# Prompt attention: value products with V as the stationary operand, two heads on two column halves

**Profile.** How to read it: one execution, slowest core, us unless ns; L and a number is a source line. 1 busy time by engine, 2 the same in 40 slices (tenths; PEclk the granted TensorE clock), 3 DMA queues, 4 the chain that set the end, 5 groups by cost and what they waited for, 6 DMA issues and landing times. The chain is left out here.

```text
span 5561.9 us, 70010 instructions
## 1 busy us (share of the span) xinstructions
PE 4637.1 (83%) x26224; PEld 3770.5 (68%) x26224; DVE 2542.9 (46%) x5251; ACT 1958.2 (35%) x3332; POOL 352.4 (6%) x531
## 2 busy tenths in 40 slices
PE   7769939999873788777862688979999999899999
PEld 7658838888762566555641356768888888687877
DVE  4889626777554444888406422332222221212233
ACT  3666713333332444676635222221111111101143
POOL 1011130000000000000020000100000000000000
PEclk9889959999986578776886788989999999999999
DMA  5243230000002110000030134431111111534311
GB/s 181 92 131 95 68 57 16 14 13 16 7 8 73 37 31 20 10 3 3 5 113 0 76 122 135 151 107 33 46 46 46 31 46 39 195 114 157 100 68 62
DMA packets 338391, 357.05 MB, mean 64 GB/s; under 512 B 146843, under 2 KB 283785, under 8 KB 331785
## 3 DMA queue, kind: packets, MB, share of 16 engines
q1 hardware_dynamic: 292537, 180.39, 12.1%
q0 software_dynamic: 45648, 173.92, 9.1%
HBM read 233.18 MB, written 122.19 MB: 64 GB/s over the span
## 5 line engine op out<-in xcount | busy, mean ns | idle before, releaser
L1094 PE MATMUL fu_ps<-fu_h_hi,fu_w_lo 128*128 128x512 f32 (+1 forms) x1760 | 654.8, 372 | 39.0 <-DVE fu_h_lo L1151 31.5
L1095 PE MATMUL fu_ps<-fu_h_lo,fu_w_hi 128*128 128x512 f32 (+1 forms) x1760 | 653.3, 371 | 0.0
L1096 PE MATMUL fu_ps<-fu_h_hi,fu_w_hi 128*128 128x512 f32 (+1 forms) x1760 | 651.7, 371 | 0.2 <-issue 0.2
L2983 PE MATMUL ap_ps<-ap_V,ap_PT 128*128 128x64 f32 x2176 | 369.2, 326 | 107.7 <-ACT ap_PT L3111 107.3
L1334 PE MATMUL fd_ps<-fd_w_lo,fd_a_hi 128*128 128x512 f32 (+1 forms) x1088 | 427.5, 393 | 23.0 <-DVE fd_w_lo L1465 18.5
L2983 PEld LDWEIGHTS ap_ps<-ap_V,ap_PT 128*128 128x128 f32 x2176 | 336.7, 236 | 158.1 <-ACT ap_PT L3111 158.0
L1335 PE MATMUL fd_ps<-fd_w_hi,fd_a_lo 128*128 128x512 f32 (+1 forms) x1088 | 425.3, 391 | 0.0
L1336 PE MATMUL fd_ps<-fd_w_hi,fd_a_hi 128*128 128x512 f32 (+1 forms) x1088 | 425.0, 391 | 0.0
L1094 PEld LDWEIGHTS fu_ps<-fu_h_hi,fu_w_lo 128*128 128x128 f32 x1760 | 336.7, 191 | 99.3 <-issue 41.0
L1095 PEld LDWEIGHTS fu_ps<-fu_h_lo,fu_w_hi 128*128 128x128 f32 x1760 | 336.8, 191 | 56.6
L1096 PEld LDWEIGHTS fu_ps<-fu_h_hi,fu_w_hi 128*128 128x128 f32 x1760 | 336.4, 191 | 57.1
(11 more groups left out here) (594 smaller groups left out, 9101.2 us busy)
## 6 DMA issues: line engine op xcount, KB each, us to landing
fd_x<-x SPq DMA_DIRECT2D x48, 512.0 KB, 4.6
aT<-fu_gate POOLq DMA_DIRECT2D x22, 1056.0 KB, 8.0
fu_w_raw<-in_ffn_up SPq DMA_DIRECT2D x44, 512.0 KB, 5.3
fd_a<-aT SPq DMA_DIRECT2D x32, 704.0 KB, 4.9
x<-fd_x POOLq DMA_DIRECT2D x32, 512.0 KB, 3.0
fd_w_raw<-in_ffn_down SPq DMA_DIRECT2D x10, 1024.0 KB, 12.2
zT<-pi_zc POOLq DMA_DIRECT2D x44, 212.0 KB, 2.2
za<-pi_za POOLq DMA_DIRECT2D x16, 546.0 KB, 3.2
```

The lines of the kernel that those rows point to most:

```text
L1094: pe.matmul(out, wl, hh, start=(k == 0), stop=False)
L1095: pe.matmul(out, wh, hl, start=False, stop=False)
L1096: mm = pe.matmul(out, wh, hh, start=False, stop=(k == KD - 1))
L2983: return pe.matmul(out, lhsT, rhs, start=start, stop=stop, skip_group_check=True)
```

**Starting point.**

- time, median of three runs: 5547.61 us
- the profiled execution's own time: 5563.85 us
- its span: 5561.9 us
- TensorE busy over the span: 4637.1 us (83%)
- VectorE busy: 2542.9 us (46%)
- ScalarE busy: 1958.2 us (35%)

**Computes.**

```python
_, sel = lax.top_k(score, top_k)                 # 256 keys per query
...
logits = jnp.einsum('btngd,btknd->btngk', qg, k_sel, ...) * (HD_A ** -0.5) + bias
logits = jnp.where(valid[:, :, None, None, :], logits, -jnp.inf)
p = jax.nn.softmax(logits, axis=-1).astype(v_sel.dtype)
o = jnp.einsum('btngk,btknd->btngd', p, v_sel)
```

**Modification.** The value products are turned round: V's 64 columns are the stationary operand, the turned weights the moving one (128 columns), and the two heads of a pair write the lower and the upper 64 partitions of the same PSUM columns. The output tile is so built transposed. It is divided by the sums of the weights in that layout: VectorE spreads the reciprocals of the sums over 64 columns (`shares`), TensorE turns that tile, ScalarE copies it (`shares_T`), and VectorE multiplies. The copies of the turned weights get four buffers in place of two; a pair's work is spread over its two slots as a list of `P` and `V` steps for both heads, and both exponentials of a pair come at the end of the pair before. The store of an output tile becomes four transfers.

```diff
-        PT = sb("PT", [P, 2, 512])
-        o_sb = sb("o", [P, NH, D])
+        PT = sb("PT", [P, 4, 512])
+        shares = sb("shares", [P, NH, D])
+        shares_T = sb("shares_T", [P, 512])
...
-        def pv_order(a):
...
+        def attend_order(a, h):
             n = len(groups(a))
+            first, then = {1: ("P0", "V0"), 2: ("P0 P1 V0", "V1"), 3: ("P0 P1 V0", "P2 V1 V2"), 4: ("P0 P1 V0 P2 V1", "P3 V2 V3")}[n]
+            return [(x[0], int(x[1])) for x in (then if h % 2 else first).split()]
+
+        def turned_groups(a, h):
+            return [g for kind, g in attend_order(a, h) if kind == "P"]
...
-        def copies_between(a, tests):
...
+        def copies_between(a, h, tests):
+            some = 1 if len(turned_groups(a, h)) > 1 else 0
+            return list(tests)[:some], list(tests)[some:]
...
-                    pool.wait_ge(*act_s.at(f"o{i - 3}", 0))
-                    pool.dma_start(t["oT"][4:8, :, (i - 3) * P:(i - 2) * P].rearrange("b p t -> p b t"), oT_sb[:, :, :]).then_inc(o_st, 16)
+                    pool.wait_ge(*vec_s.at(f"on{i - 3}", 0))
+                    for x in range(2):
+                        for two in range(2):
+                            pool.dma_start(t["oT"][4 + 2 * x:6 + 2 * x, two * D:(two + 1) * D, (i - 3) * P:(i - 2) * P].rearrange("b d t -> d b t"),
+                                           oT_sb[64 * x:64 * x + 64, two::2, :]).then_inc(o_st, 16)
...
             def attend(a, h):
-                for kind, g in pv_order(a):
-                    name = f"{kind}{a}_{h}_{g}"
+                p = h // 2
+                for kind, g in attend_order(a, h):
                     if kind == "P":
-                        b, before = p_ring[name]
-                        if before:
-                            act("e" + before[1:])
-                        act(f"E{a}_{h}")
-                        for x, k in enumerate(groups(a)[g]):
-                            mm = pe.transpose(pb[4 + b][:, x * P:(x + 1) * P], lg[:, h, k * P:(k + 1) * P], ident)
-                    else:
-                        b, _ = p_ring[f"P{a}_{h}_{g}"]
-                        act(f"e{a}_{h}_{g}")
-                        for x, k in enumerate(groups(a)[g]):
-                            mm = mul(pb[6][:, HEADS[h] * D:(HEADS[h] + 1) * D], PT[:, b, x * P:(x + 1) * P], V[:, k, 64 * (h % 2):64 * (h % 2) + 64], k == 0, k == a)
-                    mm.then_inc(*pe_s.step(name))
-
-            def turn_outputs(a):
-                vec(f"on{a}")
+                        for head in (2 * p, 2 * p + 1):
+                            name = f"P{a}_{head}_{g}"
+                            b, before = p_ring[name]
+                            if before:
+                                act("e" + before[1:])
+                            act(f"E{a}_{head}")
+                            for x, k in enumerate(groups(a)[g]):
+                                mm = pe.transpose(pb[4 + b][:, x * P:(x + 1) * P], lg[:, head, k * P:(k + 1) * P], ident)
+                            mm.then_inc(*pe_s.step(name))
+                    else:
+                        if p == 0 and g == 0 and a:
+                            vec(f"on{a - 1}")
+                        for head in (2 * p, 2 * p + 1):
+                            act(f"e{a}_{head}_{g}")
+                        for x, k in enumerate(groups(a)[g]):
+                            for q in range(2):
+                                turned = PT[:, t_ring[f"P{a}_{2 * p + q}_{g}"][0], x * P:(x + 1) * P]
+                                mm = mul(pb[6][64 * q:64 * q + 64, p * P:(p + 1) * P], V[:, k, 64 * q:64 * q + 64], turned, k == 0, k == a)
+                        mm.then_inc(*pe_s.step(f"V{a}_{p}_{g}"))
+
+            def turn_shares(a):
+                vec(f"rb{a}")
+                if a + 3 < QT:
+                    act(f"k{a + 3}")
                 for b in range(4):
-                    mm = pe.transpose(pb[7][:, b * P:(b + 1) * P], o_sb[:, 2 * b:2 * b + 2, :].rearrange("p h d -> p (h d)"), ident)
+                    mm = pe.transpose(pb[7][:, b * P:(b + 1) * P], shares[:, 2 * b:2 * b + 2, :].rearrange("p h d -> p (h d)"), ident)
                 mm.then_inc(*pe_s.step(f"oT{a}"))
...
# ScalarE
+                    between, tests = copies_between(a, h, scalar_tests(i, h))
+                    for k, g in enumerate(turned_groups(a, h)):
+                        for head in (h - h % 2, h - h % 2 + 1):
+                            name = f"P{a}_{head}_{g}"
+                            pe(name)
+                            slot, before = t_ring[name]
+                            if before:
+                                pe(valued(before))
+                            m = len(groups(a)[g]) * P
+                            act.activation(PT[:, slot, 0:m], pb[4 + p_ring[name][0]][:, 0:m], ACT.Copy).then_inc(*act_s.step(f"e{a}_{head}_{g}"))
+                        if k == 0:
+                            scalar_search(between)
...
                 if a is not None and h % 2 and ahead(a, h)[0] < QT:
-                    exponentials(ahead(a, h)[0], 2 * ahead(a, h)[1])
+                    for x in range(2):
+                        exponentials(ahead(a, h)[0], 2 * ahead(a, h)[1] + x)
+                if a is not None and h == NH - 1:
+                    pe(f"oT{a}")
+                    if a:
+                        vec(f"on{a - 1}")
+                    act.activation(shares_T[:, :], pb[7][:, :], ACT.Copy).then_inc(*act_s.step(f"r{a}"))
...
# VectorE
+            def take_shares(a):
                 act(f"E{a}_{NH - 1}")
                 dve.reciprocal(tot[:, a % 2, :], tot[:, a % 2, :]).then_inc(*vec_s.step(f"rc{a}"))
                 own(f"rc{a}")
...
+                dve.tensor_copy(shares[:, :, :], heads(tot[:, a % 2, :])).then_inc(*vec_s.step(f"rb{a}"))
+
+            def outputs(a):
+                pe(f"V{a}_{NH // 2 - 1}_{len(groups(a)) - 1}")
+                act(f"r{a}")
...
+                dve.tensor_tensor(oT_sb[:, :, :].rearrange("p b t -> p (b t)"), pb[6][:, :], shares_T[:, :], ALU.mult).then_inc(*vec_s.step(f"on{a}"))
```

More of the change, by code:

```diff
@@ L2864, in attention_prompt @@
                     vec_n += reduce_names(0, 0, 0)
-                    act_n += ["E0_0"]
+                    act_n += ["E0_0", "E0_1"]
                 a2, pair = ahead(a, h)
@@ L2868, in attention_prompt @@
                     pe_n += logit_names(a2, pair, h % 2)
+                pe_n += [f"{k}{a}_{h - h % 2 + x}_{g}" if k == "P" else f"V{a}_{h // 2}_{g}" for k, g in attend_order(a, h) for x in range(2 if k == "P" else 1)]
+                pe_n += [f"oT{a}"] if h == NH - 1 else []
+                for k, g in enumerate(turned_groups(a, h)):
+                    act_n += [f"e{a}_{h - h % 2 + x}_{g}" for x in range(2)] + (scalar_test_names(copies_between(a, h, scalar_tests(i, h))[0]) if k == 0 else [])
                 if h == 0 and a:
[L2870 to L2876, removed]
+                    vec_n += [f"on{a - 1}"]
+                if h == NH - 1:
+                    vec_n += [f"rc{a}", f"rb{a}"]
                 vec_n += vector_test_names(i, vector_tests(i, h)[:1])
@@ L2882, in attention_prompt @@
                     pe_n += logit_names(a2, pair, 1 - h % 2)
-            late = scalar_test_names(copies_between(a, scalar_tests(i, h))[1] if a is not None else scalar_tests(i, h))
+            late = scalar_test_names(copies_between(a, h, scalar_tests(i, h))[1] if a is not None else scalar_tests(i, h))
             if a is not None and h % 2 and ahead(a, h)[0] < QT:
-                late += [f"E{ahead(a, h)[0]}_{2 * ahead(a, h)[1]}"]
+                late += [f"E{ahead(a, h)[0]}_{2 * ahead(a, h)[1] + x}" for x in range(2)]
+            if a is not None and h == NH - 1:
+                late += [f"r{a}"]
             if n is None:
@@ L2907, in attention_prompt @@
                 vec_n += {NH - 4: [f"{k}{i - 1}" for k in CLOSE], NH - 3: [f"{k}{i - 1}" for k in PICK]}.get(h, [])
-        pe_n += [f"oT{QT - 1}"]
-        act_n += [f"o{QT - 1}"]
-        vec_n += [f"rc{QT - 1}", f"on{QT - 1}"]
+        vec_n += [f"on{QT - 1}"]
         pe_s, act_s, vec_s = steps_of("pe", pe_n), steps_of("act", act_n), steps_of("vec", vec_n)
@@ L2919, in attention_prompt, with valued @@
         p_ring = ring([n for n in pe_n if n[0] == "P"], 2)
+        t_ring = ring([n for n in pe_n if n[0] == "P"], 4)
+        def valued(name):
+            a, h, g = map(int, name[1:].split("_"))
+            return f"V{a}_{h // 2}_{g}"
         def read(name):
@@ L2974, in _ @@
                 pool.wait_ge(k_st[k], 32 * (QT // 2))
-            pool.wait_ge(o_st, 16 * QT)
+            pool.wait_ge(o_st, 64 * QT)
         @block.tensor
@@ L3027, in _ @@
                         logits(a2, pair, h % 2)
-                    if h == 0 and a:
-                        turn_outputs(a - 1)
                     if scores:
@@ L3032, in _ @@
                     attend(a, h)
+                    if h == NH - 1:
```

(30 more changed lines are left out.)

**Outcome.** New time over old: 0.9748, so faster.

The changed kernel took 5400.56 us (median of four, 5397.73 to 5404.27), the kernel before 5540.27 us beside it: a ratio of 0.9748, 95% interval 0.9716 to 0.9781, so 140 us less. The profiled execution of before, 5563.85 us, lies 24 us above that median, so differences of its stretches against those of the changed kernel come out somewhat too large.

The account below looks back on a forecast made before the run. Prompt attention was taken as bound by TensorE early and by a three-engine chain during the threshold search. Overlap's 60 us plus 25 for hidden copies, less 15 for late exponentials, made about 70 us less: 5475 us, range 5405 to 5560.

Parts of the forecast that it names:

- Copies of one group hide behind products of another: Attention's value products: working through two heads at once hides ScalarE's copies, saving 25 of TensorE's 107.7 us idle before them.
- the late exponentials: Prompt attention: both exponentials at a pair's end stand before the next pair's first transposes, costing an estimated 15 us.
- The column halves would overlap: Value products on TensorE: two column halves run side by side as the logits' row halves do, 369 to about 185 us.
- The new form alone gains nothing: Value products: 64 stationary and 128 moving columns take 127 ns an instruction against 129 before, so no gain without overlap.
- 60 lie on the path: Attention stage: 60 of 185 us saved shorten the kernel, a third to half in early part and last tile, little in search.
- The early part is TensorE's: Attention before about 2230 us: TensorE sets the time, busy 120 of 140 us against VectorE's 56.
- the search part a chain through three engines: Attention from about 2230 us: TensorE 107, VectorE 116, ScalarE 88 of 140 us busy; TensorE's speed sets time only in part.
- The other side: Value products: weight loads prevent column overlap and late exponentials stall transposes, giving 5580 us; a slower kernel had chance 0.12.

**Why the prediction was wrong.**

**The main cause.** The kernel got 2.5% faster by two parts that are worth about the same. In the first, the copies of the turned weights run behind the products of another group: the order over two heads with four copy buffers, and with the old products put back, gave 1.29% (about 71 us). The same order with two buffers was 0.75% slower than the kernel before, so without the room to run ahead the order gains nothing. What four buffers would give in the old order was not run, so how this part divides between order and buffers stays open. The second part is the new form of the products, 1.23% more (about 68 us): 0.73% with both heads on one column half, 0.50% from putting them side by side. The shares depend on the order of adding: with two buffers the new products are worth 2.2%, which fits a chain of transpose, copy and product in which nothing runs ahead.

**"Copies of one group hide behind products of another; I give that 25 of the 107.7 us", less 15 us for the late exponentials.** This is the step that failed. The mechanism was right, its size was not: 10 us net were forecast for the order, 71 were measured. The sum counted only waits, and put at nothing what the work between the waits would gain. With the old products put back into the changed kernel, which leaves its order and buffers alone, the wait before the products fell from 107.7 to 23.3 us, but the waits before transposes and logits grew by 64, so 20 us were left (168.8 to 148.3). The same instructions, however, were busy for 102 us less (778.4 to 676.2), in longer streaks and at a granted clock of 0.87 instead of 0.72 in tiles 1 to 8. These two traces overstate the step, as they lie 115 us apart and the medians 73; but the clock averaged over a whole execution was 0.891 to 0.894 every time, against 0.883 to 0.886 before. With two buffers in place of four, and the old products in both, that average fell to 0.878 to 0.880, and the unchanged logits took 206.0 us in place of 183.6; of the 124 us by which the stage grew, 74 were busy time of the same instructions. So what the copies' running ahead gained was time of the waits and, more still, speed of the work around them. The second part is no rule: with the new products, two buffers in place of four made the stage 55 us longer, 38 of them idle time, and the average clock hardly moved (0.891 to 0.894, against 0.895 to 0.896).

The late exponentials, both of a pair taken at the end of the pair before, cost nothing when they were moved alone in the old order: the kernel became 0.2% faster. In the new order their place was not tested; there the transposes wait 73.3 us for exponentials, 26.4 before, so the 15 us are neither shown nor refuted.

**The column halves would overlap as the row halves of the logits do, 369 us falling to about 185.** Right in kind: 64 ns an instruction, against 109 with both heads on one half, at full clock both. The total, 172.1 us, lies close to the forecast only because three steps add up to it: the order with its four buffers brought the products from 369.2 to 302.4 us, the form to 275.4, and the halves side by side took the last 103. The Trainium skill's page "TensorE: Matmul & The Clock Gate", in "Why this matters for your kernels", says that products whose outputs lie in different column groups run at once, with a speedup of 2.38 for three tiles of 32 columns; the trace agrees in kind, with 1.7 for two halves of 64.

**"The new form alone gains nothing", and of the 185 us saved by the overlap 60 lie on the path.** The total came out (68 us), by luck: two errors cancelled. The form alone gave 40 us. At full clock its products took 109 ns an instruction against 121 of the old ones in the same order; in all they took 27 us less, and the unchanged logits, at a higher clock, 26 us less. The overlap gave only 28 of the 103 us by which it shortened the products: 24 went back to logits and transposes at a lower clock, 36 to longer waits for the exponentials and for VectorE, and some 18 to the smaller groups of the stage.

**The early part is TensorE's, the search part a chain through three engines.** Right for the kernel before: tiles 1 to 8 gave 92 us (somewhat too much, as the traced execution of the kernel before lies 24 us above the median) and tiles 10 to 13, where the threshold search runs, 12. For the early part it hardly holds after the change. With seven tenths of the products left out, a single execution took 5394.46 us, 6 less than the changed kernel; tiles 1 to 8 gave 8.5 us and the search tiles none.

**The other side**, 5580 us by products that do not overlap and stalled transposes, did not come: even with both heads on one half the kernel took 5424.36 us. A slower kernel did come out of the same order when the copies could not run ahead (5604.02 us with two buffers and the old products).

What stays open is why the granted clock moves as it does: in tiles 1 to 8 it was 0.93 with the new products on one half, 0.85 side by side, 0.78 with most of them left out, and 0.72 before, where TensorE was busy as large a share of the time as on one half (84% both). These are single traces: with nothing but the exponentials moved, the old order showed 0.79 there, at the same average clock over the whole execution as before.

**What to carry to other kernels.**

A chain of product, copy and product on two engines is priced by what can run ahead, not by its waits alone: in the order over two heads, two more buffers were worth 2.0% with the slower products and 1.1% with the faster ones. Try the order and the buffers apart from the faster instruction, since the two overlap. And when an engine's work shrinks, ask what the unchanged instructions beside it now cost: here they gave back a quarter of the time by which the overlap of the halves had shortened the products, and longer waits gave back a third.

**What the runs showed of the hardware.**

Two fp32 products with 64-column stationary operands on the two column halves ran side by side: 64 ns an instruction of 128 columns, against 109 ns on one half, though their weights were loaded anew for each instruction. The same 640 logit instructions took from 157.5 us (new products on one half, an average clock of 0.906 in that execution) to 209.7 us (exponentials moved in the old order, 0.883) in the kernels run here. In the kernel before, the clock stood at 0.50 of full speed, the lower level, from 1832 to 1892 us, while TensorE was busy for 46.59 of those 60 us; in the changed kernel it was 0.70 in the first 46 us of the same tiles, with TensorE busy for 32.39 us.
